# Some of the expert weight slabs are issued by ScalarE on its own DMA queue

**Profile.** How to read it: one execution, slowest core, us unless ns; L and a number is a source line. 1 busy time by engine, 2 the same in 40 slices (tenths; PEclk the granted TensorE clock), 3 DMA queues, 4 the chain that set the end, 5 groups by cost and what they waited for, 6 DMA issues and landing times.

```text
span 2099.4 us, 52207 instructions
## 1 busy us (share of the span) xinstructions
PE 2029.3 (97%) x23955; PEld 1542.6 (73%) x23955; DVE 750.5 (36%) x1630; ACT 371.8 (18%) x669; POOL 77.9 (4%) x112
## 2 busy tenths in 40 slices
PE   9999999999999999999999999999999999999897
PEld 7776667768999977776667766777768676877655
DVE  5453454435676554553454433100001010000224
ACT  4212541111000014213532112000000000000012
POOL 1000000000000100000000001000000000000101
PEclk9999999999999999999999999999999999999998
DMA  7422222233334434222122245999999999999960
GB/s 296 171 82 92 76 89 74 96 127 126 137 138 141 161 121 177 81 82 88 68 95 101 76 146 226 387 407 376 377 412 371 411 372 401 384 363 413 349 287 25
DMA packets 67983, 440.99 MB, mean 210 GB/s; under 512 B 8144, under 2 KB 10320, under 8 KB 23856
## 3 DMA queue, kind: packets, MB, share of 16 engines
q1 hardware_dynamic: 59936, 408.58, 50.5%
q0 software_dynamic: 7280, 28.36, 3.6%
q10 hardware_dynamic: 544, 0.66, 0.1%
HBM read 419.89 MB, written 17.67 MB: 208 GB/s over the span
## 4 chain that ended last, share of the span: by engine, by line
PE 88%; DMA 7%; DVE 2%; issue 1%; ACT 1%; POOL 0%; SPq 0%; DVEq 0%; ACTq 0%; POOLq 0%
PE PJ L687 30%; PE Q L1312 11%; PE Q L1221 7%; PE PJ L1312 6%; PE Q L1334 6%; PE PJ L1221 5%; PE Q L1335 5%; DMA mix<-in_xslabs_dram 4%; DMA ring<-in_xslabs_dram 3%; PE PJ L822 3%; PE Q L698 3%; PE Q L711 2%; PE Q L693 1%; PE Q L985 1%; PE Q L801 1%
## 5 line engine op out<-in xcount | busy, mean ns | idle before, releaser
L687 PE MATMUL PJ<-u,ring 128*128 128x320 f32 x2112 | 599.2, 437 | 4.5 <-ACT mix L1599 4.4
L687 PEld LDWEIGHTS PJ<-u,ring 128*128 128x128 f32 x2112 | 396.0, 191 | 174.4 <-issue 10.3
L1312 PE MATMUL Q<-mix 128*32 128x256 f32 (+1 forms) x3072 | 235.0, 368 | 15.0 <-DMA ring<-in_xslabs_dram 12.8
L1312 PE MATMUL Q<-ring,mix 128*32 128x256 f32 (+1 forms) x3072 | 234.5, 366 | 14.8 <-DMA mix<-in_xslabs_dram 10.4
L2531 DVE TENSOR_TENSOR mix<-mix,Q 128x256 f32<-128x256 f32 (+1 forms) x24 | 9.6, 399 | 532.3 <-PE Q L1312 532.3
L1312 PEld LDWEIGHTS Q<-mix 128*32 128x32 f32 x3072 | 157.1, 111 | 50.5 <-issue 22.1
L1312 PEld LDWEIGHTS Q<-ring,mix 128*32 128x32 f32 x3072 | 154.3, 111 | 48.2 <-issue 20.5
L1312 PE MATMUL PJ<-ring,mix 128*32 128x256 f32 (+1 forms) x1536 | 136.1, 361 | 2.2 <-issue 2.2
L1312 PE MATMUL PJ<-mix 128*32 128x256 f32 (+1 forms) x1536 | 136.5, 361 | 0.8 <-issue 0.8
L1334 PE MATMUL Q<-mix 128*32 128x256 f32 x1584 | 116.7, 379 | 0.0
L1334 PE MATMUL Q<-ring,mix 128*32 128x256 f32 x1584 | 116.4, 379 | 0.0
(11 more groups left out here) (497 smaller groups left out, 2588.0 us busy)
## 6 DMA issues: line engine op xcount, KB each, us to landing
ring<-in_slabs_dram SPq DMA_DIRECT2D x122, 1024.0 KB, 4.8
ring<-in_xslabs_dram SPq DMA_DIRECT2D x108, 1024.0 KB, 13.3
mix<-in_xslabs_dram SPq DMA_DIRECT2D x108, 1024.0 KB, 13.4
mix<-in_xslabs_dram SPq DMA_DIRECT2D x32, 768.0 KB, 8.5
ring<-in_xslabs_dram SPq DMA_DIRECT2D x32, 768.0 KB, 8.7
xrows<-BR POOLq DMA_DIRECT2D x3, 896.0 KB, 5.9
stg<-xrows POOLq DMA_DIRECT2D x7, 384.0 KB, 11.6
yrows<-mix POOLq DMA_DIRECT2D x7, 384.0 KB, 8.2
```

Source lines behind the costliest of these rows:

```text
L687: last = mmul(out, w[:, k, j * 128:(j + 1) * 128], rhs[:, k, :], start=(k == 0), stop=(k == KT - 1))
L1312: last = mmul(out[TW * q:TW * q + TW, 0:w], xg[:, k, TW * g:TW * g + TW], slabs_[q][:, k, :], start=(k == 0), stop=(k == KT - 1))
```

**Starting point.**

| | before |
|---|---|
| time, median of 3 runs | 2099.69 us (2097.1 to 2102.75) |
| profiled execution, its own time | 2101.18 us |
| its span | 2099.4 us |
| TensorE matmul busy | 2029.3 us (97%) |
| ScalarE busy | 371.8 us (18%) |
| queue of the sync engine (q1) | 408.58 MB, 50.5% of 16 engines' span |
| expert slabs, 1 MB | 216 issues, median 13.3 and 13.4 us from issue to landing |
| expert slabs, 0.75 MB | 64 issues, median 8.5 and 8.7 us from issue to landing |

**Task.**

```python
def swiglu(x, wg, wu, wd):
    return (jax.nn.silu(x @ wg) * (x @ wu)) @ wd

def moe_swiglu(x, w_router, wg, wu, wd):
    logits = (x @ w_router).astype(F32)
    top_v, top_i = lax.top_k(logits, TOP_K)
    top_w = jax.nn.softmax(top_v, axis=-1)
    combine = jnp.einsum('blk,blke->ble', top_w, jax.nn.one_hot(top_i, N_EXPERTS, dtype=F32)).astype(x.dtype)
    y = jnp.zeros_like(x)
    for e in range(N_EXPERTS):
        y = y + combine[..., e:e + 1] * swiglu(x, wg[e], wu[e], wd[e])
    return y
```

**Change tried.** Slabs that follow a released gate set are four in number; the third and the fourth of them are no longer issued by the sync engine. ScalarE issues them on its own queue, behind the silu of the last group of that gate set (r % 3 == 2). Slabs that follow an up set or a down slab stay with the sync engine, and the slots, the order of use and all waits of TensorE are the same.

```diff
@@ -418,6 +418,14 @@
 
             e, i = divmod(X_ORDER[n - RX], N_X)
             return N_X + e * N_X + released(i)
+
+        def second_queue(n):
+
+            if n < RX:
+                return None
+            e, i = divmod(X_ORDER[n - RX], N_X)
+            return (e, i // 8) if i < 8 * len(WID) and i % 8 in (2, 3) else None
+
         N_OUTS = [0]
 
         def ple_bank(l, t):
@@ -502,6 +510,8 @@
 
                 for i in range(N_X):
                     n = e * N_X + i
+                    if second_queue(n):
+                        continue
                     if n < R:
                         sp.wait_ge(slab_done, first_x + n - R + 1)
                     elif n < RX:
@@ -1825,6 +1835,14 @@
                             over_flag = act.value_load(flag[0:1, 0:1], min_val=0, max_val=1)
                         for r in range(RND):
                             silu(main, e, 1, r)
+                            if r % 3 == 2:
+                                for n in range(RX, NE * N_X):
+                                    if second_queue(n) == (e, r // 3):
+                                        f, i = divmod(n, N_X)
+                                        act.wait_ge(main["slab_done"], x_free(n))
+                                        act.dma_start(xslot(X_SLOT[n])[:, 0:xwide(i)],
+                                                      xslabs[bass.ds(f * N_X + i, 1), :, 0:xwide(i)].rearrange("a p c -> (a p) c"))\
+                                            .then_inc(main["slab_in"][X_SLOT[n]], 16)
                         if e < NE - 1:
                             take_xg(main, e + 1, 1, 0)
                             take_y(main, e, 1)
```

**After the run.** The edit cost 2.4% of the run time.

The kernel became slower: 2150.22 us (2148.8 to 2152.11, 4 runs) beside 2100.6 us before (4 runs), a ratio of 1.0238, 95% interval 1.0221 to 1.0256. The profiled execution has a span of 2149.1 us, 49.7 us more than before.

The account below looks back on a forecast made before the run. It took TensorE as close to the limit in the expert stage, with 26.3 us of slab waits capping any gain, and bandwidth ending those waits. Six experts' 28 us less 2 us on 2100.6 us gave 2125 us, range 2095 to 2141.

Parts of the forecast that it names:

- A second queue adds no bandwidth and only reorders: Second expert, first gate set and up set: DMA engines already busy throughout at 385 to 425 GB/s, so only the order changes.
- The second slab of the urgent pair lands 5 us later: Slab 11, second of two for the next gate set, lands 5 us later as 2.1 MB of later slabs pass.
- Six experts at nearly 5 us make 28 us: Expert stage: of the seven experts other than the first, six each lose nearly 5 us, 28 us together.
- the first absorbs the delay in its next up set: First expert: the next up set waits for the same total of bytes, so it absorbs the delay.
- 28 less 2: Expert stage: 28 us of added delay, less 2 us for shorter backlogs later.
- smaller gaps in the later sets: Later, release-bound sets: two queues close gaps between transfers, halving 26.3 us of waits, to 2086 us; chance of faster 0.18.

**Why the prediction was right in its mechanism and half in its size.**

**The main cause.** The change made the kernel slower by 49.6 us (ratio 1.0238) because two slabs of weights that are needed later take turns on the DMA engines with two that are needed first. Between the end of the second expert's first gate set and the start of its second one, TensorE needs nearly the same bytes of the sync engine's queue, 5.0 and 4.8 MB, before and after the change; after it, the 2.10 MB of ScalarE's queue pass among them, and the last slab of the gate set lands 17.39 us after its issue for 12.79. TensorE's waits for slabs grew by 37.9 us, and its matmuls in the expert stage by 13.9 us. Two runs show the cause: with all four slabs of the set on ScalarE's queue, and so in order again, the kernel took 2099.3 us, as before, so that the second queue in itself costs nothing measurable; with one slab out of order instead of two it took 2121.9 us.

**A second queue adds no bandwidth and only reorders: right.** The DMA engines moved 385 to 425 GB/s at full share around the wait in the kernel before and 389 to 421 GB/s in the one after. The Trainium skill (the page "DMA: Bandwidth & Descriptors", section "Issuing engines are not separate DMA queues") says that DMAs of all issuing engines run on the same 16 DMA engines and interleave; the trace agrees, as the engines were full at those rates with one queue and with two.

**The second slab of the urgent pair lands 5 us later: right in size, 4.6 us in the second expert.** The waits grew by 4.3 to 6.0 us in each of the first seven experts and by 0.7 us in the last, 37.9 us in all.

**Six experts at nearly 5 us make 28 us, and the first absorbs the delay in its next up set: wrong, the first error.** The first seven experts all paid, each with 5.3 to 9.9 us in all. Windows over the whole first and last expert, of the kernel before and then of the one after (the first number behind the window is its length in us):

```profile
1292.10:1352.94 60.84, 57.88 (x1153) 44.47 (x1154) 6.67 (x16) 4.55 (x10) 2.12 (x3) 1.00 0.98 392
...
1903.12:2007.60 104.48, 95.89 (x1714) 64.35 (x1713) 19.26 (x53) 6.37 (x16) 6.19 (x7) 0.97 0.96 384
```

```profile
1289.16:1358.35 69.19, 60.82 (x1153) 42.83 (x1154) 6.66 (x16) 4.54 (x10) 3.14 (x4) 0.95 0.90 350
...
1952.79:2057.40 104.61, 95.34 (x1727) 82.03 (x1731) 20.17 (x55) 6.81 (x17) 6.19 (x7) 0.97 0.96 378
```

The first expert, which was to absorb the delay, lost 8.4 us. In the kernel before, the chain has 12.97 us of DMA ahead of its second up set, but TensorE stood still for the last 1.2 us of them only, and no more than that could be given back (start us, us, what; then that expert's wait: total us, times, longest us):

```profile
1313.52 12.97 DMA mix<-in_xslabs_dram
PE Q L1312 <- DMA mix<-in_xslabs_dram: 1.2, 1, 1.2
```

The last one lost 0.1 us, as it had waited 8.1 us for slabs before and waits 8.8 us now. The six between lost 5.3 to 9.9 us each. A stretch of DMA time on the chain of waits is no measure of what can be absorbed; the idle time at its end is.

**The clock was not in the sum: the second error.** The prediction priced only the waiting. But a wait of 7.5 us (second expert) costs more than itself: the granted clock was 0.64 in its last 4 us, 0.50 (1.2 GHz) in the first 3 us of the gate set behind it, and 0.84 in the next 3, and the gate set took 12.58 us for 10.6. Over the expert stage the matmuls took 13.9 us more. With some 5 us of unused matmuls put into each of these waits the clock stayed at 1.00 in the second expert's wait and its gate set took 10.64 us, and the changed kernel took 2133.8 us instead of 2150.2, although that expert's slab landed nearly as late, after 16.84 us.

**The sum put right:** 37.9 us of waits and 13.9 us of slower matmuls make 51.8 of the 52.7 us by which the expert stage grew; the rest of the kernel was 3.0 us shorter in the profiled execution, which leaves 49.7 us. The prediction had 28 less 2, and so 2125 us, with 2141 us as its upper end. The way to a faster kernel that it named, smaller gaps in the later sets, did not appear: with only the slabs behind the second and third gate sets on ScalarE's queue the kernel took 2102.3 us, no measurable difference. With only those behind the first gate set it took 2144.3 us. So the order costs time where the first queue has a backlog; that the backlog makes the difference is argued from the DMA engines' shares, in the second expert before 1.02 and 1.03 behind the first gate set, and 0.92 and 0.88 behind the second.

**What to carry to other kernels.**

When the DMA engines are saturated, as here, a queue is an order: put transfers that are needed one after the other on the same queue, and give a second queue only what may come at any time, since here it took about half of the engines while both had work. Before spreading issues over queues, look whether the engine that waits is waiting for an issue or for bytes. And price a new wait of TensorE with the slower matmuls behind it.

**What the runs showed of the hardware that was not expected.**

- The two queues share the engines by halves, but not from the start. In the second expert of the changed kernel, in windows of 4 us from the issue (1399 to 1403, to 1407, to 1411 us), the queues' lines are:

```profile
q1 hardware_dynamic: 142, 1.02, 76.2%
q0 software_dynamic: 81, 0.27, 21.7%
q10 hardware_dynamic: 6, 0.05, 3.1%
...
q10 hardware_dynamic: 106, 0.87, 52.6%
q1 hardware_dynamic: 103, 0.76, 45.9%
...
q1 hardware_dynamic: 122, 0.89, 53.6%
q10 hardware_dynamic: 114, 0.80, 48.2%
```

  The new queue moves 0.05 MB in its first 4 us, then about as much as the old one. The Trainium skill (the page "DMA: Bandwidth & Descriptors", section "Queues, rings and completion order") says that each DMA engine takes turns between the queues that have work, a packet at a time; the second and third window agree, 0.87 to 0.76 and 0.80 to 0.89 MB. In the first 4 us GpSimd's queue, q0, has 21.7% of the engines' time and the sync engine's 76.2%; why ScalarE's has next to none, the trace does not show.
- With such a start, and half of the engines behind it, moving the urgent pair to the second queue was no better than moving the later pair: 2150.17 and 2150.22 us.
